# An adaLN prelude rearranged over VectorE, ScalarE and GpSimd

### What does this kernel compute?

```python
cond = jax.nn.silu(c)
mod = cond @ ada_w[l] + ada_b[l]
sh1, sc1, g1, sh2, sc2, g2 = jnp.split(mod, 6, axis=-1)
h = rms_norm(x, norm_mix_g[l]) * (1 + sc1) + sh1
proj = h @ w_in0
# proj feeds a windowed attention with sinks and the RWKV-7 time mixing;
# both then go through w_out, and a gated ConvFFN follows:
x = x + g1 * (mix @ w_out[l])
x = x + g2 * conv_ffn(modulate(rms_norm(x, norm_ffn_g[l]), sh2, sc2), ...)
```

### What was edited?

The order of transfers: X and the constants, then the first two projection weights, then the adaLN weights; the row `val` is no longer loaded. ScalarE makes `cond` after all squares, and the high parts of the first weights ahead of `rstd`. VectorE multiplies X by `rstd` only (`unit_x`). ScalarE applies scale and shift, twice from the same input: once into HI (rounded) and once in place into X. VectorE makes LO, which GpSimd did before. Which steps exist is now given by eight columns (one per block of 128 steps): they zero the last step of each block in HI and X, and the transposed per-token tiles `nat` are scaled by them as they are copied out of PSUM.

```diff
             for t in range(0, KT, 2):
                 sp.dma_start(X[:, t:t + 2, :], xF[t:t + 2]...
-                if t == 2:
+                if t == 0:
                     sp.dma_start(con[:, 0:3 * P], consts[:, 0:3 * P])...
+            load_pre(0)
+            load_pre(1)
             for t in range(KT):
                 load_ada(t)
                 need(sp, "ada_mm", t - 3)
                 sp.dma_start(adas[:, t % 4, :], adaw0[t])...
-                if t == 0:
-                    sp.dma_start(val[:, :], valid)...
-                if t == 1:
-                    load_pre(0)
-                    load_pre(1)
...
-                if t == KT - 3:
-                    act.wait_ge(sem("cond"), 3)
-                    act.activation(cond[:, :], two(0), ACT.Copy)...
+            act.wait_ge(sem("cond"), 3)
+            act.activation(cond[:, :], two(0), ACT.Copy)...
...
+            split_hi(0)
+            split_hi(1)
             act.wait_ge(sem("ssq_mm"), 1)
             log(rstd[:, :], two(4), ...)
             act.activation(rstd[:, :], rstd[:, :], ACT.Exp, scale=-0.5)...
-            split_hi(0)
-            split_hi(1)
             for t in range(KT):
-                act.wait_ge(sem("h_made"), t + 1)
-                act.activation(HI[:, t, :], X[:, t, :], ACT.Copy).then_inc(sem("h_hi"), 1)
+                act.wait_ge(sem("normed"), t + 1)
+                act.wait_ge(sem("coef"), t + 1)
+                act.activation(HI[:, t, :], X[:, t, :], ACT.Identity, bias=mod[:, t:t + 1], scale=modA[:, t:t + 1]).then_inc(sem("h_hi"), 1)
+                act.activation(X[:, t, :], X[:, t, :], ACT.Identity, bias=mod[:, t:t + 1], scale=modA[:, t:t + 1]).then_inc(sem("h_made"), 1)
...
-                act.activation(nat..., ps[:, 7, :], ACT.Copy)
+                v = V_BLKV + it % 2 * NCP + cp
+                act.activation(nat..., ps[:, 7, :], ACT.Copy, scale=vec[:, v:v + 1])
...
+            def unit_x(t):
+                dve.wait_ge(sem("rstd"), 1)
+                dve.tensor_tensor(X[:, t, :], X[:, t, :], rstd[:, :], ALU.mult).then_inc(sem("normed"), 1)
+            def coefficients(t):
+                dve.wait_ge(sem("ada_used"), t + 1)
+                dve.scalar_tensor_tensor(out=modA[:, t:t + 1], ...)
+                dve.wait_ge(sem("ada_mm"), t + 1)
+                dve.tensor_tensor(mod[:, t:t + 1], ps[:, 6 + t % 2, 0:1], ..., ALU.add).then_inc(sem("coef"), 1)
+            def low_part(t):
+                before = lambda a: a.rearrange("p (j c) -> p j c", c=P)[:, :, P - 1]
+                there = vec[:, V_BLKV:V_BLKV + S // P]
+                dve.wait_ge(sem("h_made"), t + 1)
+                dve.tensor_tensor(before(HI[:, t, :]), before(HI[:, t, :]).bitcast(F32), there, ALU.mult)
+                step(dve.tensor_tensor(before(X[:, t, :]), before(X[:, t, :]), there, ALU.mult))
+                done()
+                dve.tensor_tensor(LO[:, t, :], X[:, t, :], HI[:, t, :].bitcast(F32), ALU.subtract).then_inc(sem("h_lo"), 1)
...
-            for t in range(RUN):
-                ada(t)
+            ada(0)
+            ada(1)
+            unit_x(0)
+            coefficients(0)
             for t in range(KT):
-                if t + RUN < KT:
-                    ada(t + RUN)
-                ... modA and mod of tile t, then
-                normed = step(dve.scalar_tensor_tensor(out=X[:, t, :], in0=X[:, t, :], scalar=modA[:, t:t + 1], in1=rstd[:, :], op0=ALU.mult, op1=ALU.mult))
-                done(normed)
-                dve.scalar_tensor_tensor(out=X[:, t, :], in0=val[:, :], scalar=mod[:, t:t + 1], in1=X[:, t, :], op0=ALU.mult, op1=ALU.add).then_inc(sem("h_made"), 1)
+                if t + 2 < KT:
+                    ada(t + 2)
+                if t + 1 < KT:
+                    unit_x(t + 1)
+                    coefficients(t + 1)
+                low_part(t)
...
-            split_lo(0)
-            split_lo(1)
-            for t in range(KT):
-                pool.wait_ge(sem("h_hi"), t + 1)
-                pool.tensor_tensor(LO[:, t, :], X[:, t, :], HI[:, t, :].bitcast(F32), ALU.subtract).then_inc(sem("h_lo"), 1)
-            for n in range(2, NPRE):
+            for n in range(NPRE):
                 split_lo(n)
...
             def shift_mm(t):
-                need(pe, "shift", t - 1)
+                need(pe, "coef", t - 1)
```

More of the change, by code:

```diff
@@ L72 @@
 V_HVAL, V_COND = V_JV + NJ * 8, V_JV + NJ * 8 + HALO
-V_N = V_COND + KT
+V_BLKV = V_COND + KT
+V_N = V_BLKV + S // P
 J_W0, J_A0, J_KK, J_KA, J_RK, J_G, J_B, J_N = 0, 1, 2, 3, 4, 5, 6, 8
@@ L95, in constants, with build @@
     return np.concatenate([m.astype(np.float32) for m in mats + [reset, upto]], axis=1)
-def build(nc, xF, xown, valid, adaw0, adaw, vecs, consts, wpre, wown, loraw, wout, wffn, out):
+def build(nc, xF, xown, adaw0, adaw, vecs, consts, wpre, wown, loraw, wout, wffn, out):
     with ExitStack() as ctx:
@@ L143, in build @@
         adat, cond, junk = row(132, 0, 156, ("adat", [P, 4, D]), ("cond", [P, D]), ("junk", [P, D]))
-        sqt, rstd, sqa, adas, val = row(156, 0, 192, ("sqt", [P, 2, S]), ("rstd", [P, S]), ("sqa", [P, S]), ("adas", [P, 4, D]), ("val", [P, S]))
+        sqt, rstd, sqa, adas = row(156, 0, 192, ("sqt", [P, 2, S]), ("rstd", [P, S]), ("sqa", [P, S]), ("adas", [P, 4, D]))
         pl, *pkv = row(156, 0, 192, ("pl", [P, S]), *[(f"pkv{n}", [P, S]) for n in range(2 * NJ)])
@@ L269, in _ @@
                 sp.dma_start(adas[:, t % 4, :], adaw0[t]).then_inc(sem(f"adas_in{t % 4}"), 16)
-                if t == 0:
-                    sp.dma_start(val[:, :], valid).then_inc(sem("val_in"), 16)
-                if t == 1:
-                    load_pre(0)
-                    load_pre(1)
             load_pre(2)
@@ L339, in _ @@
                 act.activation(sqt[:, t % 2, :] if t else sqa[:, :], X[:, t, :], ACT.Square).then_inc(sem("sq"), 1)
-                if t == KT - 3:
-                    act.wait_ge(sem("cond"), 3)
-                    act.activation(cond[:, :], two(0), ACT.Copy).then_inc(sem("cond"), 1)
+            act.wait_ge(sem("cond"), 3)
+            act.activation(cond[:, :], two(0), ACT.Copy).then_inc(sem("cond"), 1)
             def split_hi(n):
@@ L401, in turned @@
                 act.wait_ge(sem("nat_mm"), it * NCP + cp + 1)
-                act.activation(nat[it % 2][:, cp, :, :].rearrange("p a b -> p (a b)"), ps[:, 7, :], ACT.Copy).then_inc(sem("nat"), 1)
+                v = V_BLKV + it % 2 * NCP + cp
+                act.activation(nat[it % 2][:, cp, :, :].rearrange("p a b -> p (a b)"), ps[:, 7, :], ACT.Copy, scale=vec[:, v:v + 1]).then_inc(sem("nat"), 1)
             def own_copy(m):
@@ L644, in ada @@
                                          op1=ALU.mult, accum_out=mod[:, n + KT:n + KT + 1]).then_inc(sem("ada_used"), 1)
+            def unit_x(t):
[3 more added lines that the diff above has]
+                dve.wait_ge(sem("ada_used"), t + 1)
+                dve.scalar_tensor_tensor(out=modA[:, t:t + 1], in0=mod[:, KT + t:KT + t + 1], scalar=sbias[:, t:t + 1],
+                                         in1=vec[:, V_GMIX + t:V_GMIX + t + 1], op0=ALU.add, op1=ALU.mult)
+                dve.wait_ge(sem("ada_mm"), t + 1)
+                dve.tensor_tensor(mod[:, t:t + 1], ps[:, 6 + t % 2, 0:1], vec[:, V_ADAB + t:V_ADAB + t + 1], ALU.add).then_inc(sem("coef"), 1)
@@ L647, in _ @@
             done()
             dve.wait_ge(sem("cond"), 4)
-            dve.wait_ge(sem("val_in"), 16)
-            for t in range(RUN):
-                ada(t)
+            ada(0)
+            ada(1)
+            unit_x(0)
+            coefficients(0)
             for t in range(KT):
-                if t + RUN < KT:
-                    ada(t + RUN)
[L655 to L665, removed]
-                done(normed)
-                dve.scalar_tensor_tensor(out=X[:, t, :], in0=val[:, :], scalar=mod[:, t:t + 1], in1=X[:, t, :],
-                                         op0=ALU.mult, op1=ALU.add).then_inc(sem("h_made"), 1)
@@ L1142, in _ @@
                         pre_block(n, t - AHEAD)
-            pe.wait_ge(sem("shift"), KT)
+            pe.wait_ge(sem("coef"), KT)
             pe.wait_ge(sem("rstd"), 1)
@@ L1650, in vectors @@
                             full(RMS_EPS), full(LNX_EPS), full(1e-30), full(NEG if core == 0 else 0.0), scol, conv, jvecs,
-                            np.broadcast_to(there(core)[S - TOK:S - OWN], (P, HALO)), cols(A["c"][0])], axis=1)
+                            np.broadcast_to(there(core)[S - TOK:S - OWN], (P, HALO)), cols(A["c"][0]),
+                            np.broadcast_to(there(core)[P - 1::P], (P, S // P))], axis=1)
         return np.ascontiguousarray(v.astype(np.float32))
@@ L1683 @@
             "xF": frame, "xown": np.ascontiguousarray(frame[:, :, FIRST:].transpose(1, 0, 2)),
-            "valid": np.ascontiguousarray(np.broadcast_to(there(core), (P, S))), "vecs": vectors(core), **shared,
+            "vecs": vectors(core), **shared,
         })
```

### Where does the old version spend its time?

One profiled execution on the slowest core, in us unless ns is written; L12 is line 12 of the kernel. 1 busy time (PEld: TensorE's weight loads), 2 busy tenths in 40 slices (PEclk: granted clock), 3 DMA queues, 4 the chain that ended last, 5 costly groups with the idle time before them and its releaser, 6 DMA issues.

```text
span 669.1 us, 10767 instructions; the slowest of 8 cores (666.3 to 669.1 us)
## 1 busy us (share of the span) xinstructions
PE 613.0 (92%) x4055; PEld 522.9 (78%) x4055; DVE 458.8 (69%) x858; ACT 313.6 (47%) x595; POOL 215.9 (32%) x163
## 2 busy tenths in 40 slices
PE   0669799999987899999999999999999899999997
PEld 0558578888875778787888778787887799999996
DVE  3499998892578766886678667775552357777775
ACT  4511212122465767486666857483642273333331
POOL 0043542120046443351425343442100043444431
PEclk9959899999997799999999999999999998888887
DMA  8987089955500001000100001000205199999400
GB/s 246 335 288 218 23 227 305 306 208 189 157 1 1 8 1 64 2 9 1 64 1 1 1 1 64 1 1 1 97 1 189 59 306 340 344 338 343 158 1 31
DMA packets 16690, 82.54 MB, mean 123 GB/s; under 512 B 1664, under 2 KB 2432, under 8 KB 13824
## 3 DMA queue, kind: packets, MB, share of 16 engines
q1 hardware_dynamic: 16640, 81.86, 37.5%
HBM read 81.33 MB, written 0.52 MB: 122 GB/s over the span
## 4 chain that ended last, share of the span: by engine, by line
PE 77%; DVE 11%; ACT 3%; DMA 3%; issue 2%; SPq 2%; POOL 1%; DVEq 0%; ACTq 0%
PE ps L1100 73%; DMA adat<-adaw 3%; DVE X L663 3%; PE ps L1182 2%; DVE X L667 2%; PE ps L1372 1%; DVE junk L643 1%; DVE sh L823 1%; SPq L259 1%; SPq L263 1%; POOL wlo L1021 0%; SPq L253 0%; SPq L269 0%; ACT L556 0%; POOL LO L1030 0%
## 5 line engine op out<-in xcount | busy, mean ns | idle before, releaser
L1100 PEld LDWEIGHTS ps<-h,slot 128*128 128x128 f32 x704 | 95.9, 217 | 3.5 <-issue 1.7
L1100 PE MATMUL ps<-h,slot 128*128 128x130 f32 x704 | 96.2, 303 | 1.5 <-DVE h L977 1.5
L1094 POOL TENSOR_TENSOR dlo<-slot,dhi 128x1024 fp32r<-128x1024 f32 x22 | 51.9, 2360 | 133.2 <-ACT dhi L596 133.2
L466 ACT ACTIVATE XR<-ps 128x512 fp32r<-128x512 f32 x144 | 78.9, 597 | 12.8 <-PE ps L1100 10.4
L643 DVE SCALAR_TENSOR_TENSOR junk<-adat,cond 128x1024 f32<-128x1024 f32 x40 | 66.9, 1672 | 14.4 <-DMA adat<-adaw 12.0
L861 DVE TENSOR_TENSOR Pm<-ps,con 128x256 fp32r<-128x256 f32 x80 | 33.7, 423 | 38.7 <-PE ps L1100 37.8
L1073 POOL TENSOR_TENSOR Tr<-Tr,con 128x256 fp32r<-128x256 f32 x32 | 23.3, 727 | 114.4 <-DVE Tr L873 114.4
L823 DVE SCALAR_TENSOR_TENSOR sh<-sh,pend,ps 64x64 f32<-64x64 f32 x128 | 35.7, 279 | 35.0 <-PE ps L1100 32.9
L1100 PE MATMUL ps<-XR,Pm 128*128 128x256 f32 (+1 forms) x320 | 55.8, 298 | 0.0
L1100 PE MATMUL ps<-HI,whi 128*128 128x512 f32 x144 | 46.9, 408 | 5.7 <-POOL LO L1030 5.3
L1005 DVE TENSOR_TENSOR alo<-gu,ahi 128x128 fp32r<-128x128 f32 x22 | 45.5, 2066 | 0.8
(11 more groups left out here) (235 smaller groups left out, 1376.0 us busy)
## 6 DMA issues: line engine op xcount, KB each, us to landing
slot<-wffn SPq DMA_DIRECT2D x22, 1536.0 KB, 21.4
adat<-adaw SPq DMA_DIRECT2D x40, 512.0 KB, 6.5
wring<-wown SPq DMA_DIRECT2D x5, 1024.0 KB, 6.2
wraw<-wpre SPq DMA_DIRECT2D x9, 512.0 KB, 5.7
X<-xF SPq DMA_DIRECT2D x4, 1024.0 KB, 11.9
adas<-adaw SPq DMA_DIRECT2D x8, 512.0 KB, 14.0
wo<-wout SPq DMA_DIRECT2D x4, 1024.0 KB, 5.7
con<-consts SPq DMA_DIRECT2D x1, 736.0 KB, 9.0
```

Source lines behind the costliest of these rows:

```text
L466: act.activation(XR[:, 4 * g + 2 * b:4 * g + 2 * b + 2, :, :].rearrange("p a b c -> p (a b c)"), ps[:, 2 * g + b, :], ACT.Copy).then_inc(s ...
L1094: pool.tensor_tensor(dlo[:, f % 4, :], slots[f % RING][:, 2 * D:], dhi[:, f % 4, :].bitcast(F32), ALU.subtract).then_inc(sem("dlo"), 1)
L1100: return pe.matmul(dst, lhsT, rhs, start=start, stop=stop, skip_group_check=True)
```

### How long did it take before?

| What | Value |
| --- | --- |
| Time, median of 3 runs | 672.55 us (672.22 to 673.61) |
| Span of the profiled execution, slowest core | 669.1 us |
| Busy, of the whole span | PE 613.0 us, VectorE (DVE) 458.8, ScalarE (ACT) 313.6, GpSimd (POOL) 215.9 |
| VectorE, `ada` multiply and sum on one tile: with GpSimd idle / mean of the 40 | 1.22 us / 1.67 us |
| ScalarE, high part of one tile (L357) | 1.06 us |
| GpSimd, low part of one tile (L1030), mean | 2.41 us |
| PE, six products of one tile and block: at full clock / at half clock | 1.4 us / 2.6 us |
| Last squares of X begin on ScalarE | 21.76 us, just after the copy of `cond` at 20.84 us |
| `rstd` done | 31.24 us |
| First high part begins / first low part ends | 41.94 us / 45.42 us |
| DMA moved in the stretches 0 to 20 us / 20 to 30 us / 30 to 41 us | 261 / 340 / 336 GB/s |

### What happened to the run time?

The edit saved 2.4% of the run time.

The changed kernel takes 655.68 us (median of 4 runs, lowest 654.6) against 672.38 us for the kernel before on the same chip. The ratio is 0.9755, 95% interval 0.9732 to 0.9779: faster by 16.5 us, with 14.9 to 18.0 us in the interval. The longest span in the profile went from 669.1 to 654.1 us.

The account below looks back on a forecast made before the run. VectorE bounds the start of block 2 before; after, VectorE and PE need 4.7 us a tile. Sooner start, loop and clock put block 2 at 72 to 76 us, 11 to 15 earlier: 672.55 minus 13 is 659.5 us, range 656 to 663.5.

Parts of the forecast that it names:

- VectorE paced the prelude before: Work up to projection block 2, before the change: VectorE sets the pace, at about 6.0 us a tile.
- both engines would need 4.7 us a tile after: Prelude tiles after: VectorE one ada, two plain passes, small ones; PE 16 shift matmuls and two products; 4.7 us each.
- the tie that was forecast: Prelude tiles after the change: VectorE and PE both forecast at 4.7 us a tile.
- ScalarE's two passes: Prelude tiles after the change: two ScalarE passes take 2.1 us a tile and hide.
- GpSimd's silence: Prelude: a VectorE pass beside a GpSimd low part takes about 3.3 us, against about 1.28 alone; after, GpSimd is quiet.
- The start: Before the loop: rstd at 28 us, first high part at 30 instead of 41.94, first product at 37 to 41, not 46.8.
- The loop's length: First product to block 2: five tiles of 4.7 us, three without shift matmuls at 2.8, plus the clock's 4 us.
- the clock's 4 us: Start of the loop: PE's clock, 0.52 from 41 to 53 us, makes the first two tiles cost about 4 us more.
- the gain survives to the end: After block 2: block 3's weights are asked for equally early, so 11 to 15 us should last; 13 was subtracted.
- The way to the other side: Loop through three engines keeps PE at half clock: 8.7 us a tile, block 2 at about 97, 682 us; slower 0.04.

### Why the prediction missed by a little

The kernel was forecast at 659.5 us, 656 to 663.5, from 672.55; it took 655.68 us. The direction held, and so did the main mechanism, that VectorE's passes set the pace and taking work off VectorE frees PE. What failed is the size of one term, the length of the loop of tiles in which PE makes the first products.

**The main cause.** Before, VectorE set the pace of the prelude: 6.0 us a tile (passes of the kernel before that begin at 43.25, 49.23 and 55.24 us), for three full passes, two of which took 1.2 to 1.3 us and one 3.3 because a GpSimd pass ran beside it. The change took scale and shift off VectorE. That alone, with the orders of before, four scale products ahead and the low parts still on GpSimd, cut the time from PE's first product to projection block 2 from 40.4 to 32.1 us and gave a ratio to the kernel before of 0.9874 (0.9851 to 0.9897). Four kernels that keep the old arithmetic, with the orders and the number of scale products made ahead of the first tile as before or as after, all take 40.4 to 40.9 us for that stretch; four with the new arithmetic take 31.6 to 32.1. The rest is a sooner start. Each kernel on the way down adds one or two things: 87.17 us before, 79.91 with scale and shift on ScalarE, 74.82 with two scale products ahead instead of four and the low parts on VectorE, 71.66 with the new orders too (the frame and the first projection weights transferred ahead of the adaLN weights, the mask row not at all, the weights' high parts made ahead of rstd, cond after the squares). That is 7.26, 5.09 and 3.16 us, 15.5 us in all. The shares depend on the order in which the parts are added: with the old arithmetic, the new orders and two products ahead bring block 2 forward by 4.9 us (to 82.24 us), and the rest of the change, the new arithmetic above all, then by 10.6. Of the 15.5 us, 6.9 us are before the first product (46.80 to 39.89) and 8.6 in the loop (40.4 to 31.8).

**That VectorE paced the prelude before, and that both engines would need 4.7 us a tile after: right for PE, too high for VectorE.** PE took 4.56 us (46.95 to 60.63 us for three tiles) and had no idle time in the loop. VectorE took 3.9 us a tile where it did not wait (its scale products begin at 36.01, 39.91 and 43.80 us), and then waited for PE up to 1.7 us a tile. So the tie that was forecast was none, and PE alone sets the pace. ScalarE's two passes were forecast at 2.1 us a tile and took 2.47; they stayed hidden.

**That GpSimd's silence mattered: overrated.** The forecast counted on GpSimd being quiet. With the low parts put back on GpSimd, the stretched VectorE pass was there again (3.39 us), but block 2 started only 0.6 us later (72.23 against 71.66 us), since VectorE gave up a pass of its own in exchange: 4.80 us a tile against PE's 4.56.

**The start: right, in part by luck.** It was forecast that rstd would be done at 28 us and PE's first product begin at 37 to 41; they came at 27.90 and 39.89 us. The first high part was forecast at 30 us and came at 32.18, because the second scale product ran beside a weight split (2.64 us instead of 1.22), which cost nothing: the low part of the first tile was done at 36.10 us, and PE was busy until 39.89 us with three sets of shift matmuls at half clock, 10.59 us for what takes 1.84 us a set at full clock. Luck is that 1.6 of the 3.3 us by which rstd came sooner were not the reordered squares: PE did the four matmuls that sum them in 1.98 us instead of 3.55, which nothing in the forecast counted on.

**The loop's length: mis-sized, and the step that failed.** It was put as "five tiles of 4.7 us, three without shift matmuls at 2.8, and the clock's 4 us", 35.9 us. It took 31.8 us:

| Part | Forecast, us | Measured, us |
| --- | --- | --- |
| tiles with shift matmuls | 5 x 4.7 = 23.5 | 4 x 4.56 = 18.2 |
| tiles without | 3 x 2.8 = 8.4 | 4 tiles, 60.63 to 71.66: 11.0 |
| half clock | 4 | 7.06 (39.89 to 46.95) - 4.56 = 2.5 |
| sum | 35.9 | 31.8 |

The failed step is the count of tiles. PE runs three tiles ahead with its shift matmuls, and does a fourth set before the first product, so only four sets of the eight are left in the loop, not five. That miscount is worth 4.7 - 2.8 = 1.9 us, the clock 1.5 (only the products of one tile ran at half clock), the rates 0.7. The sum from the start at 39.89 would have been 75.8 us; a start at 37 to 41 us and 35.9 us of loop make 72.9 to 76.9 us for block 2, of which the forecast made 72 to 76, and even the lower end lies above the measured 71.66. So 15.5 us were gained there where 13 were taken for the middle.

**That the gain survives to the end: right.** 15.5 us at block 2 were still 15.6 at the end of block 8, 15.2 at 521 us and 15.0 at the end of the span. The other kernels agree: with two scale products ahead alone block 2 started 0.2 us sooner and the time did not move (ratio 1.0002, 0.9978 to 1.0025), with the orders as well it was 4.9 us, and 2.4 to 5.1 us of time.

**What stays open.** The times moved by 16.7 us, the profiled spans by 15.0. In the timed runs of the kernel after the time was 1.8 us above the longest span; the same 1.8 on 669.1 us gives 670.9, below every timed run of before (672.06 and up), so the profiled execution of before may have been a quick one. No run tests this. With a gain of 15.0 us instead of 16.7 the time would have lain in the forecast range.

**The way to the other side did not come.** It was that the new loop through three engines would keep PE at half clock, for 682 us. PE was at 0.50 from 30 to 45 us, busy nearly all the time, and back at 1.00 from 47 us on; the loop did bind VectorE to PE (waits of 0.57 to 1.7 us), but never PE to it: from 41 to 69 us PE was busy throughout.

### What carries over to other kernels?

A loop over engines has one pace, that of its slowest engine. Moving a full pass from the engine that sets it to one with room (here ScalarE, busy 3.18 us of 16 in the loop) pays until the next engine sets it, and beyond that nothing more is to be had: freeing VectorE from GpSimd as well gave 0.6 us. Parts of a sooner start can be worth far more together than alone (0.4 us for the orders, 0.2 us for fewer products ahead, 4.9 together), as each alone only runs into what the other removes: the last weights to land, or the weight splits that then run beside the first tile. And when work is software-pipelined, count which iterations still have which part in them before multiplying.

### What did the runs show of the hardware that was not expected?

**The same four matmuls took 1.8 times as long while the granted clock showed 1.00.** The sums of squares are four 512-column matmuls. PE's timeline in the kernel after:

```profile
23.67 1.98 PE L1110 MATMUL ps<-sqa,con 128*128 128x512 f32 x4 [1.74 <-DVE sqa L625]
```

Before, the same four took 3.55 us from 25.45 us on, after PE had idled 4.65 us, though the windows of 25 to 31 us show a granted clock of 1.00. So 1.6 us of the 3.3 us by which rstd came sooner were PE's speed, and only the rest the sooner squares. The other six traces do not settle why. After 4.65 us of idle time the four took 3.78 us in three of them, with the clock shown as 1.00 in two and 0.50 in the third. After 1.28 and 1.70 us they took 1.98 us, but after 1.84 us, in the kernel before with new orders and two products ahead, 3.40 us at a shown 1.00. So the length of the idle time alone does not account for it.

**A ScalarE pass with two column operands is dearer.** The high part as a plain copy took 1.06 us, with scale and shift from columns 1.24. The page "ScalarE: Activation LUTs" of the Trainium skill, section "What ACT_TABLE_LOAD costs", gives about 93 ns for each such operand; by that rule, the trace agrees (0.18 us for two).

**The same kernel differs by 16 us between chips.** The kernel before took 672.4 us on one chip and 655 to 658 on the two others. The windows of the last stage, in the kernel after on the first chip, then with the low parts on GpSimd on another:

```profile
521.00:640.00 119.00, 118.91 (x788) 113.73 (x789) 81.11 (x149) 46.83 (x92) 49.66 (x21) 0.82 0.75 255
```

```profile
523.00:638.00 115.00, 109.67 (x832) 102.81 (x830) 91.07 (x161) 48.32 (x94) 52.07 (x22) 0.99 0.80 263
```

The granted clock is 0.82 on the first and 0.99 on the other (0.83 in the kernel before on the first chip, 0.99 or 1.00 in all six traces on the others), and the last stage, the same code in both, runs from 521.09 us to the end of the span (654.1) in 133.0 us there and from 522.17 (to 638.4) in 116.2 us here. So a time taken on one chip is not to be set beside a time taken on another.
